# A two-layer diffusion block on one core: relative bias written out later, first splits around the first tile's, band mask by f32r products

## The diff under test

Three edits. First, POOL's one large DMA of the bias, and the wait for it, move behind the rotary and behind the wait for `mixed`; the clearing of `rpb_sb` moves behind it, and the 22 blocks of zeros follow as before. Second, around the first chunk of the first input projection DVE makes `wlo` of slot 8, then `hl` of tile 0, then `wlo` of slot 9 (it was 8, 9, then `hl`), and PE starts tile 0 when slot 8 is split and waits for slot 9 only ahead of the tile's second half. Third, DVE copies the identity and the mask once into a new tile `band` of type float32r, and the 16 mask products read both from there.

```diff
+                band = sb("band", [P, 3 * P], F32R, s)
...
             pool.wait_ge(bias["rows"], 16 * HEADS_O)
-            n_rows = HEADS_O * ROW_SHIFTS
-            pool.dma_start(bass.AP(bias_dram.tensor, 0, [[GRID_W * P, n_rows], [P, GRID_W], [1, P]]),
-                           bass.AP(rpb_sb, 0, [[P, n_rows], [0, GRID_W], [1, P]])).then_inc(bias["wrote"], 16)
-            pool.wait_ge(bias["wrote"], 16)
...
                 rotate(pool, chain, t, 1, rot_b).then_inc(qk["pool"], 1)
                 pool.wait_ge(qk["pool"], t + 1)
+            pool.wait_ge(mixed, 1)
+            n_rows = HEADS_O * ROW_SHIFTS
+            pool.dma_start(bass.AP(bias_dram.tensor, 0, [[GRID_W * P, n_rows], [P, GRID_W], [1, P]]),
+                           bass.AP(rpb_sb, 0, [[P, n_rows], [0, GRID_W], [1, P]])).then_inc(bias["wrote"], 16)
+            pool.wait_ge(bias["wrote"], 16)
             pool.memset(rpb_sb[:], 0.0).then_inc(st["pool"], 1)
             pool.wait_ge(st["pool"], 4)
-            pool.wait_ge(mixed, 1)
...
                 modulate(i)
                 if i == 0:
-                    split_to(WIN0_S + 1)
+                    split_to(WIN0_S)
                 split(i)
-                if i == 1:
-                    split_to(WIN0_S + 2)
+                split_to(WIN0_S + 1 + (i > 0))
...
+            dve.tensor_copy(band[:], const[:, C_IDENT:C_WIN + 2 * P]).then_inc(st["vec"], 1)
...
-                        use(s + 1)
+                        use(s)
                         for t in tiles:
                             pe.wait_ge(tile_ready, t + 1)
                             tile(t, 0)
+                            if t == tiles[0]:
+                                use(s + 1)
                             tile(t, 1)
...
+                        pe.wait_ge(st["vec"], 3)
                         for i in range(2):
-                            ins = pe.matmul(ps[:, 2 * (at % 2) + i, c0:c0 + P], ident, const[:, C_WIN + t * P:C_WIN + (t + 1) * P],
+                            ins = pe.matmul(ps[:, 2 * (at % 2) + i, c0:c0 + P], band[:, 0:P], band[:, (t + 1) * P:(t + 2) * P],
                                             start=False, stop=True)
```

## The computation

```python
m = silu(c) @ w_mod + b_mod                       # 6 modulation vectors per stream (latent, context)
y = mixer(rms_norm(x) * g * (1 + m[1]) + m[0])    # attention
x = x + m[2] * rms_norm(y) * g_post
x = x + m[5] * rms_norm(ffn(rms_norm(x) * g2 * (1 + m[4]) + m[3])) * g2_post
# layer 0: mixer = 8 global heads | 8 windowed heads (|i-j| <= 128, with a sink), q/k norm and rotary on part
#          s_win = where(allowed, q @ k.T, -1e30);  ffn = dense SwiGLU, 2816 wide
# layer 1: mixer = 16 heads of neighbourhood attention: s_loc = q @ k.T + bias[h, row offset, column offset]
#          inside a clamped window, -1e30 outside;  ffn = top-2 of 8 experts, SwiGLU 3584 wide
```

## Where the time went without the edit

| | before |
|---|---|
| time, median of 3 runs | 2003.79 us (2002.93 to 2004.69) |
| the profiled execution | 2002.3 us, of which the span is 2000.6 us |
| PE busy | 1838.0 us, 92% of the span |
| DVE busy | 1343.2 us, 67% |
| ACT busy | 1095.8 us, 55% |
| POOL busy | 87.6 us, 4% |
| DMA | 536.86 MB, mean 268 GB/s |
| mean granted TensorE clock | 0.963 |

### Its profile

How to read it: one execution, slowest core, us unless ns; L and a number is a source line. 1 busy time by engine, 2 the same in 40 slices (tenths; PEclk the granted TensorE clock), 3 DMA queues, 4 the chain that set the end, 5 groups by cost and what they waited for, 6 DMA issues and landing times.

```text
span 2000.6 us, 25731 instructions
## 1 busy us (share of the span) xinstructions
PE 1838.0 (92%) x9252; PEld 1466.2 (73%) x9252; DVE 1343.2 (67%) x1127; ACT 1095.8 (55%) x1031; POOL 87.6 (4%) x121
## 2 busy tenths in 40 slices
PE   3869989999999999977679999999999999999994
PEld 1745657788778888846558888888888888888883
DVE  1545554644474455254558988888898888888885
ACT  2214453443454343244347777777777777777773
POOL 2020002100000000021000000000000000000000
PEclk8889999999999999998789999999999999999997
DMA  9544695955555544331359999999999999999993
GB/s 350 187 179 168 238 293 184 295 182 185 182 168 186 184 155 147 95 90 27 109 213 393 365 391 375 378 379 371 384 363 392 376 374 380 363 391 361 384 373 125
DMA packets 262080, 536.86 MB, mean 268 GB/s; under 512 B 34208, under 2 KB 79440, under 8 KB 262016
## 3 DMA queue, kind: packets, MB, share of 16 engines
q1 hardware_dynamic: 236144, 502.85, 70.1%
q0 software_dynamic: 8464, 28.96, 4.4%
q10 hardware_dynamic: 17408, 4.20, 1.0%
HBM read 512.34 MB, written 23.59 MB: 268 GB/s over the span
## 4 chain that ended last, share of the span: by engine, by line
PE 86%; DVE 5%; ACT 3%; issue 2%; DMA 2%; SPq 0%; ACTq 0%; POOL 0%; POOLq 0%; DVEq 0%
PE ps L1337 25%; PE ps L1339 25%; PE ps L1338 25%; PE ps L1526 2%; PE ps L1545 2%; PE ps L1355 1%; PE ps L1739 1%; PE ps L1506 1%; DMA raw<-in_e_w_mod 1%; ACT whi L633 1%; DVE neg_max L1040 1%; PE ps L1560 1%; DVE wlo L903 1%; PE ps L1511 0%; PE ps L1449 0%
## 5 line engine op out<-in xcount | busy, mean ns | idle before, releaser
L903 DVE TENSOR_TENSOR wlo<-raw,whi 128x2048 fp32r<-128x2048 f32 x428 | 978.8, 2291 | 321.9 <-ACT whi L633 321.3
L633 ACT ACTIVATE whi<-raw 128x2048 fp32r<-128x2048 f32 x428 | 819.3, 1917 | 391.4 <-PE ps L1339 385.6
L1337 PE MATMUL ps<-whi,hh 128*128 128x512 f32 x1504 | 596.2, 396 | 18.5 <-DVE hl L965 7.5
L1339 PE MATMUL ps<-wlo,hh 128*128 128x512 f32 x1504 | 589.4, 392 | 0.0
L1338 PE MATMUL ps<-whi,hl 128*128 128x512 f32 x1504 | 588.3, 391 | 0.0
L1337 PEld LDWEIGHTS ps<-whi,hh 128*128 128x128 f32 x1504 | 284.6, 189 | 76.5 <-issue 16.3
L1339 PEld LDWEIGHTS ps<-wlo,hh 128*128 128x128 f32 x1504 | 284.1, 189 | 60.2
L1338 PEld LDWEIGHTS ps<-whi,hl 128*128 128x128 f32 x1504 | 284.8, 189 | 57.0
L1337 PE MATMUL ps<-whi,m_hth 128*128 128x512 f32 x448 | 177.1, 395 | 1.9 <-DVE m_htl L1287 1.9
L1339 PE MATMUL ps<-wlo,m_hth 128*128 128x512 f32 x448 | 177.3, 396 | 0.0
L1338 PE MATMUL ps<-whi,m_htl 128*128 128x512 f32 x448 | 177.0, 395 | 0.0
(11 more groups left out here) (214 smaller groups left out, 1490.9 us busy)
## 6 DMA issues: line engine op xcount, KB each, us to landing
raw<-in_o_w_gate SPq DMA_DIRECT2D x224, 512.0 KB, 5.3
raw<-in_o_w_up SPq DMA_DIRECT2D x224, 512.0 KB, 5.8
raw<-in_o_w_down SPq DMA_DIRECT2D x224, 512.0 KB, 5.2
raw<-in_e_w_mod SPq DMA_DIRECT2D x48, 512.0 KB, 9.4
raw<-in_o_w_mod SPq DMA_DIRECT2D x48, 512.0 KB, 6.3
raw<-in_e_w_gate SPq DMA_DIRECT2D x44, 512.0 KB, 4.0
raw<-in_e_w_up SPq DMA_DIRECT2D x44, 512.0 KB, 4.9
raw<-in_e_w_down SPq DMA_DIRECT2D x44, 512.0 KB, 4.3
```

Source lines behind the costliest of these rows:

```text
L633: act.activation(whi[:, n % SPLIT, :], raw[:, s % RAW, :], ACT.Copy).then_inc(hi_ready, 1)
L903: dve.tensor_tensor(wlo[:, n % SPLIT, :], raw[:, s % RAW, :], whi[:, n % SPLIT, :].bitcast(F32), ALU.subtract).then_inc(lo_ready, 1)
L1337: pe.matmul(out, lh, rh, start=start, stop=False)
L1339: return pe.matmul(out, lh, rl, start=False, stop=stop)
```

## Forecast, written ahead of the run

PE is busy almost throughout, the start bound by DMA bytes; 9.4 + 1.1 + 2.5 = 13.0 us off gave 1989.3 (profiled) or 1990.8 (median), predicted 1990.6 us, 8-in-10 range 1986.8 to 1995.8.

## Timing with the edit

The edit saved 0.65% of the run time.

The changed kernel took 1990.33 us in the median of 4 runs (1988.89 to 1992.37), the kernel before 2003.36 us in the same session (4 runs, 2002.48 to 2004.69). The ratio is 0.9935, with a 95% interval of 0.9918 to 0.9952: 13.0 us less. The profiled execution has a span of 1988.3 us, 12.3 less than the one before, at a mean granted clock of 0.967.

The account below looks back on a forecast made before the run.

Parts of the forecast that it names:

- The likeliest case: Whole kernel: the forecast as summed, 13.0 us gained, 1990.6 us; chance 0.62.
- A: Start: it moves less than the bytes say, last slot only 5 us earlier; 1995.2 to 1996.5 us; chance 0.10.
- D: Output projection: write and zeros starve the weight stream, landings above some 24 us; slower, near 2012 us; chance 0.04.
- Edit 1, the start: Modulation at the start: without the bias write ahead, the last slot lands 9.4 us earlier, near 35.4; bounds 8.6 to 9.8.
- a quarter: Start: the share of the bytes binding it that nobody needs for hundreds of microseconds.
- Edit 1, the new place: Output projection: the moved write shares engines with the weight stream; priced at 0, up to 9.6 us if cover is gone.
- The cover of 33 us: Output projection: SP fills six slots ahead; a slot issued at 358.18 is split 33 us later, hiding slower landings.
- POOL's issue: POOL issuing the write might hold up DVE at its new place; taken as 0, 1.3 us lost at worst.
- Edit 2: First input-projection chunk: PE starts 2.2 us earlier, 1.1 kept, the rest a wait for tile 2; bounds 0 to 2.2.
- Edit 3: Masked pairs in windowed attention: two products take 0.24 us instead of 0.55, 8 pairs gain 2.5 us; bounds 0 to 3.4.
- the 3.5 us worked out from it: Masked pairs: by the skill page a pair costs 0.11 us, so 3.5 us gained and the whole sum 14.0.
- rival B: Start: the clock stays at 2.4 GHz, up to 1.4 us more gained, 1989.4 us; chance 0.15.

Follow-up runs that it names:

- the second trace of the changed kernel: The changed kernel, unaltered, measured again on another occasion against the kernel before: 1989.19 us, ratio 0.9939.
- doubled: The changed kernel with the bias written out twice, one write after the other, at the first output projection: 1989.02 us, ratio 0.9933.
- The filled kernel: All three edits, bias write after the last modulation slot, plus extra unread products in PE's pauses, timed against the kernel before: 1984.62 us, ratio 0.9908.
- edit 3 alone: The kernel before with only the mask products changed to read identity and mask from the f32r tile `band`: 1998.27 us, ratio 0.9982.

## Afterwards

### Why the prediction was right, and where its steps were off

The prediction was 1990.6 us, the time 1990.33. The likeliest case happened, but the sum came out right partly by two errors that cancel. Rivals A and D did not happen: the last slot is multiplied from 34.71, and no landing at the new place took more than 21.1 us, where D needed more than 24.

- **Edit 1, the start.** Predicted 9.4 (bounds 8.6 to 9.8), measured 10.09, 10.14 in the second trace of the changed kernel and 10.58 alone. The mechanism was right, the term too small and its upper bound too low. The same engines moved 407 GB/s instead of 398 once the write was gone: the 7.2 MB between 17.1 and 34.7 us would have taken 0.4 us longer at the old rate. That the write was what held the rate down is not shown: loads alone moved 389 from 44.8, and with the write among them 391 from 38 to 58 in the kernel with the write after the last slot. The rest of the excess, 0.3 to 0.8, was not separated; the start before varies by 0.9 us between three traces (48.60 to 49.48). The prediction's "a quarter" of the bytes is too low for the full stretch: it is 3.67 of 10.4 MB there. And q0 was not silent before 60, as it was said to be: it carried 0.12 MB of small loads, too few to matter.
- **Edit 1, the new place.** Priced at 0, and 0 it was, doubled too. The two numbers behind it were too kind: the write landed in 19.9 us (321.89 to the clearing at 341.80), not within 15, though the engines were only 0.77 busy meanwhile, and landings of `raw` reached 21.1 us, not 10.9. The cover of 33 us held with less to spare than I said.
- **POOL's issue.** VectorE's held-up instruction now takes its normal time, and the gating one at the new place is unharmed. The timelines of the changed kernel:

```profile
18.62 0.75 DVE L947 TENSOR_SCALAR f_tmp<-x_lat,rstd 128x1024 f32<-128x1024 f32 x1
...
321.89 2.45 POOL L580 DMA_DIRECT2D bias_scratch<-rpb_sb  x1 [188.59 <-PE ps L1340]
...
322.95 1.28 DVE L993 SCALAR_TENSOR_TENSOR f_tmp<-ps,rstd,f_gate 128x1024 f32<-128x1024 f32 x1
```

  The instruction that took 2.06 us beside the issue takes 0.75, and the one at 322.95 takes 1.28 while POOL issues for 2.45 us. The Trainium skill ("SBUF — State Buffer", section "Who interferes with whom") has a DVE instruction with at most one input in SBUF contend with GpSimd only in the two-port modes. The trace agrees as far as it goes: the one that was held up (2.06 us) reads and writes SBUF, the one that was not (1.28 us) takes `ps` from PSUM.
- **Edit 2.** Predicted 1.1 of 2.2, measured 1.04 with the others and 1.0 alone. The new wait of about 1 us for tile 2 (1.03) and 25.1 us from first product to chunk 1 (25.16) came as worked out; the wait alone varies from 0.30 to 1.38 between the traces, with how long tile 0 runs at 1.2 GHz. The filled kernel showed the reason, that VectorE binds the chunk, by taking the other suspect away.
- **Edit 3.** Predicted 2.5, from 0.24 us for a pair; a pair takes 0.28, so 8 x 0.27 = 2.2, and 1.96 to 2.0 by the shifts. The term was over-sized: a 128-column product takes 0.14 us on average, no less than a 256-column one. PE in the changed kernel:

```profile
161.26 0.44 PE L1519 MATMUL ps<-band 128*128 128x128 f32 x2
161.54 1.06 PE L1530 MATMUL ps<-const,qkv 128*128 128x128 f32 x8
```

  The Trainium skill ("TensorE: Matmul & The Clock Gate", section "Wait — 56ns, not 53.3ns?") has 55.6 ns per warm product of 128 columns; here two f32r ones took 270 to 280 ns with their weight loads. The measurement decides: the page's figure does not hold for these two, and the 3.5 us worked out from it did not come.
- **What the sum left out.** It treated all that follows the start as moving rigidly. It does not: between traces the granted clock after PE's pauses differs, and the shift moves by 0.6 to 2.5 us at the q/k stretch, the output projection, the dense network and the odd attention. For the q/k stretch and the odd attention the rows above show that it is the clock; for the other two that is inferred. The measured terms sum to 10.09 + 1.04 + 1.96 = 13.1, the trace's span fell by 12.3, and the second trace's by 13.0. The clock stood in the prediction only as a possible gain at the start (rival B), not as a loss or gain later on. That is the step that failed; it did little to the median, because in this kernel the gains and losses nearly cancel, which is luck.

What stays open: why the two traces of the changed kernel get different clocks after the same pauses, why the clock stayed up between the slots in two kernels and not in five, and why the median gain of edit 3 alone (4.4 us) is twice the 2.0 us that its masked pairs show.

### What to carry to other kernels

Here a transfer that nobody needed yet cost its full engine time while it stood ahead of the one transfer that the chain waited for, and nothing 20 us later, even while the DMA engines were still full: ask which landing ends the wait, not how full the engines are. When two engines feed each other tile by tile, moving work out from under the first tile gains only until the slower engine's total sets the pace; work out the ready time of each later tile. In a kernel that is bound by TensorE, lay the same instruction of two traces side by side from start to end: steps at an edit are its gain, and steps elsewhere ask for another cause, the granted clock of the stretch first of all. Filling a long wait with products that nobody reads can win time back (4.0 us here), as long as nothing else is due at the same moment, as the landing of slot 8 was at the start.

### What the runs showed of the hardware

- With a DMA share of 1.02 to 1.05 the engines moved 407 GB/s (modulation weights alone), 398 (the same with the 3.67 MB write), 389 (the loads after them) and 391 (loads and the write, from 38 to 58 us): a full share is not one rate.
- Two f32r products of 128 x 128 with their weight loads took 0.27 to 0.28 us where two plain float32 ones took 0.55; f32r products of 256 columns were 0.12 us apart, so halving the columns brought nothing.
- With waits of 1.5 us between modulation slots of 1.06 us the granted clock was still 2.4 GHz at the last slot in two kernels (1.06 us), and had fallen to 1.2 by then in five traces (1.93 to 1.94 us). In the five the slot before the last took 1.06, 1.72, 1.93 or 1.94 us, and no write was running yet.
- The same 141 products and their waits in the odd attention took 18.45, 17.10 and 15.59 us in traces with a mean granted clock of 0.81, 0.90 and 1.00.
- Extra products in PE's waits raised the mean granted clock from 0.968 to 0.976 in one session and shortened the kernel by 4.0 us, although PE had more to do.
